# Reordering the prologue of a streaming encoder block: conv ahead of gating, two weight units held, narrow halo columns

## The edit

It reorders the prologue and what feeds it. The first three conv channels of tile 1 come before tile 1's gating (`sp`), and the second half of tile 2's norm behind it; half of the shift DMAs of tile 1 are issued by GpSimd. Units 0 and 1 keep their slots until tile 2 has used them, all slots are dealt by who is free first, and units 4 and 5 are kept at their second use. `x` of tile 3 is loaded eight stages later, `x` of the halo and the constants after the first cast. The halo tile computes 32 columns (units 0, 1) or 2 (unit 2, `sp`) of its 128. An `up` unit of tile 1 has one bank for its halo sums, evicted once.

```diff
+def first_col(ti, u):
+    return 0 if ti else (HALO - 32 if u < 2 else HALO - 2)
 def kept_late(u):
-    return u >= 17 or (u >= 6 and u % 2 == 1)
+    return u >= 17 or u in (4, 5) or (u >= 6 and u % 2 == 1)
...
 def start_order():
-    order = load_x(1) + load_x(0)
     n1, n0, n2 = norm_order("g1", 1), norm_order("g1", 0), norm_order("g1", 2)
-    order += [n1[0], n1[1], n1[2], n1[3], n0[0], n0[1], n0[2], n0[3]]
-    order += [("in", 1, 0), ("in", 0, 0), ("in", 0, 1), ("cev", 0), ("in", 1, 1)]
-    order += load_x(2) + [("shift", 1), ("keep",), ("wsm",), ("diag",)]
-    order += [("in", 1, 2), ("in", 0, 2), ("bsp",), ("invv", 1), ("invv", 0), ("vln", 1), ("vln", 0), n2[0]]
-    order += [("sp", 1, ch) for ch in range(4)] + [("hconv",)] + [("sp", 0, ch) for ch in range(4)] + [n2[1], n2[2], n2[3], ("cev", 1)]
-    order += [("conv", 1, ch) for ch in range(4)] + [("st2", 1), ("st2", 0), ("lna", 1), ("lna", 0), ("in", 2, 0)]
+    order = load_x(1) + load_x(0) + n1 + [n0[0], ("in", 1, 0)] + n0[1:]
+    order += [("in", 1, 1), ("in", 0, 0), ("in", 0, 1), ("cev", 0), ("shift", 1)]
+    order += load_x(2) + [("keep",), ("wsm",), ("diag",)]
+    order += [("in", 1, 2), ("in", 0, 2), ("bsp",), ("invv", 1), ("invv", 0), ("vln", 1), ("vln", 0), ("hconv",), ("cev", 1)]
+    order += [n2[0]] + [("conv", 1, ch) for ch in range(3)] + [n2[1]] + [("sp", 1, ch) for ch in range(4)]
+    order += [n2[2], n2[3], ("conv", 1, 3), ("st2", 1), ("lna", 1), ("in", 2, 0)]
+    order += [("sp", 0, ch) for ch in range(4)] + [("st2", 0), ("lna", 0), ("in", 2, 1), ("shift", 2)]
     order += [("out", 1, 4), ("out", 0, 4), ("out", 1, 5), ("out", 0, 5)]
     m1, m0 = norm_order("g2", 1), norm_order("g2", 0)
-    order += [m1[0], m0[0], ("in", 2, 1), m1[1], m0[1], m1[2], m1[3], m0[2], m0[3], ("in", 2, 2), ("shift", 2)]
+    order += [m1[0], m0[0], ("in", 2, 2), m1[1], m0[1], m1[2], m1[3], m0[2], m0[3], ("invv", 2)]
...
         if ti == 1:
-            put(0, ("invv", 2))
             put(1, ("vln", 2))
             put(2, ("cev", 2))
             for i, stage in enumerate(load_x(3)):
-                put(i, stage)
+                put(8 + i, stage)
...
-        if uses and unit_of(uses[-1]) == unit_of(s):
-            uses[-1] = s
+        held = [n for n, x in enumerate(uses) if unit_of(x) == u]
+        if held and (held[-1] == len(uses) - 1 or (s[0] == "in" and s[1] <= 2 and u < 2)):
+            n = held[-1]
+            uses[n], last_at[n] = s, i
...
+    for n in range(NSLOT, len(uses)):
+        slot = min(range(NSLOT), key=lambda i: last_at[holder[i]])
+        slot_of.append(slot)
+        prior.append(holder[slot])
+        holder[slot] = n
...
-                        group(label, [(w[:, k, e * 128:(e + 1) * 128], y1_of(ti)[:, k, :]) for k in range(KD)], bank(label)[:, 0:T], normed)
+                        group(label, [(w[:, k, e * 128:(e + 1) * 128], y1_of(ti)[:, k, c0:T]) for k in range(KD)], bank(label)[:, 0:T - c0], normed)
...
+            act.wait_ge(d_const, 1)
+            act.activation(out=rsb[:, 0:1], in_=onesm[:, 0:1], func=AF.Square)
             for stage in order:
...
-            for part in range(3):
+            for part in range(2):
                 pool.wait_ge(x_in[1][part], 16)
...
+                if kind == "shift" and stage[1] == 1:
...
+                    for r in range(4):
+                        for j in (1, 3):
+                            pool.dma_start(out=ash_i[32 * r:32 * r + 32, j, :, :],
+                                           in_=a_i[32 * j:32 * j + 32, r:r + TT + 28, :]).then_inc(s_half, 16)
...
                     if ti == 2 and part == 0:
                         sp.wait_ge(w_cast[NSLOT - 1], 16)
+                    if ti == 0:
+                        sp.wait_ge(w_cast[0], 16)
```

More of the change, by code:

```diff
@@ L231, in bank_plan @@
                 take(("val", stage[1], jj))
-                if stage[1] == 1:
-                    take(("yh", jj))
+            if stage[1] == 1:
+                take(("yh", stage[2]))
         elif kind == "dn":
@@ L253, in last_group @@
     if stage[0] == "up":
-        return ("yh", 2 * stage[2] + 1) if stage[1] == 1 else ("val", stage[1], 2 * stage[2] + 1)
+        return ("yh", stage[2]) if stage[1] == 1 else ("val", stage[1], 2 * stage[2] + 1)
     return None
@@ L274, in build_nc @@
     norm_no = {s[1:]: m for m, s in enumerate(x for x in order if x[0] == "sq")}
-    uses, use_no = [], {}
-    for s in order:
-        if unit_of(s) is None:
+    uses, use_no, last_at = [], {}, []
+    for i, s in enumerate(order):
+        u = unit_of(s)
+        if u is None:
             continue
-        if uses and unit_of(uses[-1]) == unit_of(s):
-            uses[-1] = s
+        held = [n for n, x in enumerate(uses) if unit_of(x) == u]
+        if held and (held[-1] == len(uses) - 1 or (s[0] == "in" and s[1] <= 2 and u < 2)):
+            n = held[-1]
+            uses[n], last_at[n] = s, i
         else:
+            n = len(uses)
             uses.append(s)
-        use_no[s] = len(uses) - 1
+            last_at.append(i)
+        use_no[s] = n
+    slot_of, prior, holder = list(range(NSLOT)), [None] * NSLOT, list(range(NSLOT))
+    for n in range(NSLOT, len(uses)):
[3 more added lines that the diff above has]
+        holder[slot] = n
     fills, keeps, kept_count, scratch = [], [], [], {}
@@ L289, in build_nc @@
     for n, s in enumerate(uses):
-        u, slot = unit_of(s), n % NSLOT
+        u, slot = unit_of(s), slot_of[n]
         casts = seen[u] == 0 or (seen[u] == 1 and kept_late(u))
@@ L324, in build_nc @@
         s_shift = sem("s_shift")
+        s_half = sem("s_half")
         a_sq = sem("a_sq")
@@ L399, in build_nc @@
         yc1 = g[:, 14:22, :]
-        cc1 = (vt[:, 0, :], acc[0][1][:], acc[1][0][:], small[:])
+        cc1 = (acc[0][1][:], acc[1][0][:], small[:], vt[:, 0, :])
         cu_h = acc[1][1][:].rearrange("p (c t) -> p c t", c=4)
@@ L407, in build_nc @@
         st_mu_h, st_t_h, st_ra_h = acc[2][1][:, 392:394], acc[2][1][:, 394:396], acc[2][1][:, 396:398]
-        sg_h = bbuf[0][:, 0:HALO]
+        sg_h = bbuf[0][:, 0:2]
         bst_h = bbuf[1][:, 0:6].unsqueeze(1)
@@ L420, in build_nc @@
         rsem = lambda label: free[plan[label][0]]
-        slot_w = lambda n: ring[n % NSLOT][:].rearrange("p (k e) -> p k e", k=KD)
+        slot_w = lambda n: ring[slot_of[n]][:].rearrange("p (k e) -> p k e", k=KD)
         up_no = lambda ti, jj: (ti - 1) * NFC + jj
@@ L481, in _ @@
                     how, count = fills[n]
-                    pe.wait_ge((w_cast if how == "cast" else w_full)[n % NSLOT], count)
+                    pe.wait_ge((w_cast if how == "cast" else w_full)[slot_of[n]], count)
                 if kind == "bsp":
@@ L505, in _ @@
                     _, ti, u = stage
+                    c0 = first_col(ti, u)
                     T = tile_len(ti)
@@ L523, in _ @@
                         pe.wait_ge(free[b], use - 1)
+                    t0 = first_col(ti, 2)
                     for s in range(nsub):
@@ L526, in _ @@
                             c0 = ch * 128 + hh * 64
-                            mm = pe.matmul(psb[b][64 * hh:64 * hh + 64, s * 128:(s + 1) * 128], vln_of(ti)[:, s, c0:c0 + 64],
-                                           wsm[:, 2 * ch + hh, :], start=True, stop=True)
+                            mm = pe.matmul(psb[b][64 * hh:64 * hh + 64, s * 128:(s + 1) * 128 - t0], vln_of(ti)[:, s, c0:c0 + 64],
+                                           wsm[:, 2 * ch + hh, t0:128], start=True, stop=True)
                     mm.then_inc(full[b], 1)
@@ L534, in _ @@
                         pe.wait_ge(d_diag, 1)
-                    pe.wait_ge(s_shift, 16 * 16 * ti)
+                        pe.wait_ge(s_half, 16 * 8)
+                    pe.wait_ge(s_shift, 16 * (16 * ti - 8))
                     b, use = plan[stage]
@@ L579, in _ @@
                         group(("val", ti, jj), [(wv(k), y[:, k, :]) for k in range(KD)], bank(("val", ti, jj))[:, :])
[L580 to L589, removed]
+                    if ti == 1:
+                        b, use = plan[("yh", j)]
+                        if j == 0:
+                            pe.wait_ge(d_y, norm_no["g2", 0] * KD + KD)
+                        if use > 1:
+                            pe.wait_ge(free[b], use - 1)
+                        for i in range(4):
+                            for k in range(KD):
+                                mm = pe.matmul(psb[b][:, 2 * i:2 * i + 2], w[:, k, i * 128:(i + 1) * 128], yh[:, k, :],
+                                               start=k == 0, stop=k == KD - 1)
+                        mm.then_inc(full[b], 1)
                 elif kind == "dn":
@@ L592, in _ @@
                     f0, cnt = DN_GROUPS[gi]
-                    rv = ring[n % NSLOT][:, 0:cnt * 512].rearrange("p (c e) -> p c e", c=cnt)
+                    rv = ring[slot_of[n]][:, 0:cnt * 512].rearrange("p (c e) -> p c e", c=cnt)
                     if sw == 0:
@@ L660, in _ @@
```

(71 more changed lines are left out.)

## What the kernel has to compute

```python
y = rms_norm(h, mix_norm_g)
z = y @ w_in + b_in                       # 1024 -> 2048: a_val, a_gate, b_u, b_v (512 each)
a = a_val * sigmoid(a_gate)
A = silu(layer_norm(causal_dwconv(a, conv_a_w)))         # 31 taps
v = layer_norm(gelu(b_v))                 # blocks of 128 positions, 8 heads x 64 channels
B = gelu(b_u) * (tril(w_spatial) @ v + b_spatial)
h = h + concat([A, B]) @ w_out
g, v = split(causal_dwconv(rms_norm(h) @ w_up, conv_f_w))  # 3 taps, 2 x 2816
h = h + (silu(g) * v) @ w_down
out = rms_norm(h)
```

## Where the time went without the edit

| | |
|---|---|
| time, median of 3 | 1499.88 us (1495.72 to 1682.04) |
| the profiled execution | 1495.82 us, span of its slowest core 1494.2 us |
| busy, share of the span | PE 1416.9 us (95%), ACT 853.9 us (57%), DVE 842.3 us (56%), POOL 502.6 us (34%) |
| chain that ended last | PE 70%, ACT 8%, DMA 8%, issue 6%, DVE 4% |
| moved | 267.40 MB, mean 179 GB/s |

### One profiled run, no edit

How to read it: one execution, slowest core, us unless ns; L and a number is a source line. 1 busy time by engine, 2 the same in 40 slices (tenths; PEclk the granted TensorE clock), 3 DMA queues, 4 the chain that set the end, 5 groups by cost and what they waited for, 6 DMA issues and landing times.

```text
span 1494.2 us, 25380 instructions; the slowest of 8 cores (1484.5 to 1494.2 us)
## 1 busy us (share of the span) xinstructions
PE 1416.9 (95%) x7724; PEld 641.7 (43%) x7864; DVE 842.3 (56%) x1593; ACT 853.9 (57%) x1359; POOL 502.6 (34%) x559
## 2 busy tenths in 40 slices
PE   5789898999999999999999999999999999999996
PEld 2434443444444444444444444444444444444443
DVE  2755565336962378543874459633785438744852
ACT  3455666327774288543885367841885438844852
POOL 0001463203750038400653027510383016531760
PEclk9999999999999999999999999999999999999999
DMA  8998993668969965438544476437554385344632
GB/s 183 225 245 174 219 205 113 141 163 219 254 201 223 230 226 173 161 134 227 169 165 169 139 198 210 157 135 187 202 173 160 134 228 174 125 141 160 207 134 78
DMA packets 59843, 267.40 MB, mean 179 GB/s; under 512 B 6976, under 2 KB 19520, under 8 KB 35392
## 3 DMA queue, kind: packets, MB, share of 16 engines
q1 hardware_dynamic: 54816, 231.17, 49.0%
q0 software_dynamic: 4896, 34.61, 14.1%
HBM read 242.29 MB, written 40.37 MB: 189 GB/s over the span
## 4 chain that ended last, share of the span: by engine, by line
PE 70%; ACT 8%; DMA 8%; issue 6%; DVE 4%; SPq 2%; POOL 1%; ACTq 0%; DVEq 0%; POOLq 0%
PE ps L474 47%; PE ps L602 18%; DMA ring<-w_all 4%; PE ps L542 4%; ACT mx L638 2%; DMA scr<-ring 2%; DVE xb L776 2%; SPq L1035 2%; DMA ring<-scr 1%; ACT L650 1%; POOL g L925 1%; ACT bb L726 1%; DVE vln L812 1%; DVE acc L899 1%; ACT st_r L650 1%
## 5 line engine op out<-in xcount | busy, mean ns | idle before, releaser
L474 PE MATMUL ps<-y,ring 128*128 128x512 bf16 x3507 | 788.1, 381 | 27.2 <-DMA ring<-w_all 5.4
L474 PEld LDWEIGHTS ps<-y,ring 128*128 128x128 bf16 x3584 | 347.7, 98 | 446.5 <-issue 43.3
L950 POOL TENSOR_TENSOR acc<-acc,bb 128x510 f32<-128x510 f32 x176 | 223.9, 1272 | 580.3 <-DVE acc L899 579.5
L602 PE MATMUL ps<-g,ring 128*128 128x512 bf16 x1383 | 310.0, 380 | 5.2 <-DMA ring<-w_all 3.8
L925 POOL TENSOR_TENSOR g<-acc 128x510 bf16<-128x510 f32 x176 | 226.0, 1286 | 7.5 <-ACT acc L616 7.2
L602 PEld LDWEIGHTS ps<-g,ring 128*128 128x128 bf16 x1408 | 138.1, 98 | 171.7 <-issue 7.0
L724 ACT ACTIVATE acc<-ps,vecs_s 128x510 f32<-128x510 f32 x176 | 136.8, 777 | 48.7 <-PE ps L474 33.9
L776 DVE SCALAR_TENSOR_TENSOR y<-xb,vecs_s,st_r 128x512 bf16<-128x512 f32 x128 | 86.2, 747 | 136.5 <-ACT st_r L653 136.5
L638 ACT ACTIVATE mx<-xb 128x512 bf16<-128x512 f32 x184 | 99.1, 618 | 98.3 <-PE ps L474 69.8
L906 DVE SCALAR_TENSOR_TENSOR acc<-ps,vecs_s,acc 128x510 f32<-128x510 f32 x176 | 131.7, 748 | 19.0 <-DVE acc L903 0.9
L729 ACT ACTIVATE acc<-ps,vecs_s 128x510 f32<-128x510 f32 x176 | 137.4, 781 | 7.7 <-PE ps L474 7.6
(11 more groups left out here) (123 smaller groups left out, 1010.3 us busy)
## 6 DMA issues: line engine op xcount, KB each, us to landing
ring<-scr SPq DMA_DIRECT2D x138, 1024.0 KB, 5.6
ring<-w_all POOLq DMA_DIRECT2D x30, 1024.0 KB, 13.6
scr<-ring SPq DMA_DIRECT2D x21, 1024.0 KB, 11.4
ash<-a SPq DMA_DIRECT2D x128, 135.0 KB, 5.8
xb<-xs SPq DMA_DIRECT2D x33, 512.0 KB, 6.9
outT<-xb SPq DMA_DIRECT2D x64, 256.0 KB, 6.3
ring<-scr SPq DMA_DIRECT2D x12, 768.0 KB, 4.2
ring<-w_all POOLq DMA_DIRECT2D x4, 768.0 KB, 14.9
```

The source lines that it names most:

```text
L474: mm = pe.matmul(out, lhsT, rhs, start=(i == 0), stop=(i == len(pairs) - 1))
L602: mm = pe.matmul(psb[b][:, :], rv[:, c, i * 128:(i + 1) * 128], g[:, f0 + c, :], start=f0 + c == 0, stop=f0 + c == NFC - 1)
L950: pool.tensor_tensor(out=ag[:, 2:TT], in0=ag[:, 2:TT], in1=bbuf[jj % 2][:, 2:TT], op=ALU.add).then_inc(p_add, 1)
```

## On the chip

Run time went up by 0.63%.

The changed kernel took 1507.89 us (median, 1501.79 to 1523.07), the kernel before, run beside it, 1498.87 us. The ratio is 1.0063, with a 95% interval of 1.0044 to 1.0082: slower by more than its measurement is uncertain. Its cores lie further apart than before, 1488.2 to 1509.1 us against 1484.5 to 1494.2 us; that of the slowest, core 1, is shown here.

A forecast was written before the change was run, and what follows sets the result against it. In the first 180 us, where the change acts, TensorE was taken to set the end, waiting for four things. The savings sum to 18 us off the profiled 1495.8 us: 1478 us, range 1467 to 1490 us.

The forecast's parts named there:

- a hold of 4 us for one norm: Tile 2's norm, on VectorE behind the gating, may hold that tile's first unit for some 4 us.
- The start: First weights: casts after two parts of x, table load ahead, halo's x stepping aside save about 2 us.
- Halo columns: Halo matmuls of the first three units: computing fewer columns saves 2.9 us in all.
- The gating wait: Layer norm feeding the gating: three conv channels cover TensorE's 7.1 us wait; 3 us net.
- The held units: First unit's reload for tile 2: 5.0 us of wait and 1.8 us of slow start go, say 6.5 us.
- The up unit: Cast of an up unit: most of a 5.4 us wait and its slow restart go; 4 us.
- The sum: All savings in the first 180 us: 18 us off the profiled 1495.8 us, giving 1478 us.
- Later tiles stay as they are.: After the first 180 us, where the change acts, the later tiles were expected to stay unchanged.
- The way to slower that was named: Two of four slots held: out and up units queue behind keeps and casts, four or five waits, about 1510 us.

The follow-up runs named there:

- the three edits: Changed kernel with halo x right behind tile 1's x, halo gating and norm behind tile 2's second input unit, reload ahead of shift: 1493.8 us, ratio 0.9989.

## Review

### Why the prediction was wrong

Main cause of the slowdown: the new prologue removed the waits it was to remove, but put three stops of its own into TensorE's path (the halo's x behind the first cast, the halo's norm sums behind a bank that ScalarE frees late, a weight reload behind 16 shift DMAs). With these three taken out, and all else of the change left in, the ratio to the kernel before went from 1.0063 to 0.9989 (0.996 without its two executions of 1509 us), and the output projection of tile 4 started at 603.2 us (mean of eight cores) instead of 617.9; the kernel before starts it at 611.2. The stops thus cost 14.7 us and more than ate a gain of 8.0. The step of the prediction that failed: its sum counts the waits that go and, but for a hold of 4 us for one norm, puts those that the new order makes at nothing; the halo's later x it even counts as a gain.

Point by point:

- The start (earlier casts, a table load taken ahead, the halo's x stepping aside), put at 2 us to the good. TensorE did begin on the weights earlier, at 19.8 us instead of 21.6 (mean; 21.2 with the halo's load put back). But that the halo's x steps aside was the costliest loss: it landed at 34 us, its norm sums stood ahead of the second unit in the order, TensorE waited 4.0 to 5.7 us on all cores, and on the slowest ran the next two units in 8.8 us each instead of 7.1. The bias behind the third unit started 7.2 us later than before. With the load put back alone the kernel took 1500.39 us. What failed here: the load was moved, and nobody asked which matmul, in an order shared by all engines, needs it next.
- Halo columns (32 or 2 computed instead of 128), put at 2.9 us. The price of a narrow matmul was right (32 of 32 columns in about 0.95 us), but the second unit's groups waited for banks: the 64 took 44.63 to 48.94 on core 1, 4.3 us against 3.74 before. What comes off the matmuls came back as a wait for VectorE.
- The gating wait (conv channels put ahead of it), 7.1 us less a hold of 4 for tile 2's norm. Right in kind: the wait went on all cores, and from the bias to the layer norm sums of tile 1 the mean fell from 35.9 to 27.0 us. The hold was there too: that first unit of tile 2 took 88.7 to 100.9 on core 1, 5 us over the usual 7.1.
- The held units (0 and 1 keep their slots for tile 2), put at 6.5 us. The reload wait (3.1 to 5.4 us on five cores, before) went, and two others came just there: 4.0 to 4.6 us for the bank, on all cores, with a slow unit (9.38 us) behind it, and 2.9 to 8.8 us on five cores for the reload of the fourth unit, which holding the first two doesn't spare. With the halo's sums moved behind the second unit alone the kernel took 1499.54 us; with the reload issued ahead of the shift alone, 1503.03. The bank plan and the issue queue were not read for the new order.
- The up unit (a wait for its cast), put at 4 us. Right in kind: the wait of 2.4 to 5.9 us went on all cores, with its low clock. But just ahead of the up units five cores now stop for the reload, and with that stop taken out TensorE stands there for the norm, 0.24 to 0.29 us before each of six or seven matmuls.
- The sum, 18 us. Even with the three stops out, the gain at the conv of tile 2 was 7.3 us: next to nothing (0.4) up to the bias (start and halo columns, put at 4.9), 6.9 behind it (gating wait, held units and up unit, put at 13.5). From the first unit to the bias TensorE took 28.3 us, before 28.2, with 2.0 us of idle time that was not there before (means). So these terms were too large as well; the waits that went came back in part as waits for norms and short groups.
- One bank per unit for the halo sums had no term. The 2.6 us wait of those sums for VectorE near 250 us, on all cores, and what followed it are gone, and from the conv to the output projection of tile 2 the mean fell from 54.2 to 49.7 us. That the bank did it is read from the place of the wait; no run tests it alone.
- "Later tiles stay as they are." They did not: from the output projection of tile 2 to that of tile 4 the changed kernel took 358.8 us against 353.9, with waits of up to 5.8 us for casts in the down projection. Undoing the two extra casts gave back about 1 us; which change the rest comes from stays open. It cancels the gain of the point before: from the conv of tile 2 to the output projection of tile 4 the kernel before took 408.1 us, the changed one 408.5.
- The way to slower that was named, units queueing behind each other's casts, gave nearly the right time, 1510 us against 1507.89, by luck, for mostly another reason. Only the cast waits of the later tiles belong to it.

The granted clock shows what a stop costs beyond itself. Core 1 of the changed kernel, by stretch (PE, PEld, DVE, ACT, POOL, granted clock, DMA share, GB/s):

```profile
33.00:39.00 6.00, 4.50 (x16) 1.89 (x17) 0.00 (x0) 4.92 (x13) 0.00 (x0) 0.50 1.03 216
40.00:49.00 9.00, 6.78 (x88) 3.99 (x86) 7.27 (x15) 3.57 (x8) 0.00 (x0) 1.00 0.49 128
50.00:53.00 3.00, 3.00 (x9) 1.03 (x7) 2.81 (x11) 1.12 (x1) 2.25 (x5) 0.50 0.51 131
```

A clock of 0.50 is 1.2 GHz, 1.00 is 2.4. The unit behind the 4.04 us stop ran its first part at 0.50. Then the clock was back at 1.00 for the rest of it, and fell a second time behind three waits of 0.64 to 0.79 us between narrow halo matmuls: the 8.75 us of the second unit fall there. Five of the eight cores had this second fall. With the three edits the clock was 1.00 on all cores from 20 to 60 us, where behind the first unit TensorE stood for 1.9 us at most.

The Trainium skill says, in "DMA: Bandwidth & Descriptors", section "Issuing engines are not separate DMA queues", that DMAs started by different engines end up on the same 16 DMA engines and interleave. The trace agrees: the reload, issued by SyncE while GpSimd's casts and the shift's copies were under way, landed after 19 us instead of the median 5.6; the shift's copies are SyncE's own, so how much of it is GpSimd's part is not shown.

The Trainium skill says, in "ScalarE: Activation LUTs", section "What ACT_TABLE_LOAD costs", that a table load takes about 1283 ns; the trace has 1.28 us for the one that stood between the layer norm and the sigmoid which was to free the bank.

### What to carry to other kernels

When stages are reordered to fill a wait, go through every resource the new order touches (the next consumer of each load that moved, the bank that each group gets in turn, the queue that each transfer is issued from) and look for the last release ahead of TensorE. Small work, such as eight matmuls for two halo columns, stops the whole engine if its bank or input is late; put it behind a unit that has nothing to wait for. And count a stop with the slow matmuls behind it.

### Not expected of the hardware

A stop of 4 to 5 us cost about half as much again: on the slowest core the 32 matmuls behind it took 8.8 to 9.8 us instead of 7.1. Three waits under 0.8 us between narrow matmuls were followed by a lowered clock too (0.50 from 50 to 53 us). And the recorded clock does not show every slow start: the first unit of the changed kernel, behind 6.98 us of waiting on core 1, took 9.44 us, its first matmuls 0.43 us apart, as where the clock reads 0.50, and the later ones 0.22, while the record has 1.00 throughout:

```profile
21.00:30.00 9.00, 8.98 (x31) 3.71 (x32) 0.05 (x1) 0.00 (x0) 0.00 (x0) 1.00 1.00 189
```

The cores of one kernel differed in how long the same transfers took: the same reload made TensorE wait 8.8 us on core 2 and under 1.2 us on cores 3, 4 and 7.
